# The second full attention takes the form of the first: scaling ahead of transposes, outputs by channel, tiles in pairs

### What is the reference?

```python
q_b = axial_rope(rms_norm(b_q.reshape(b, s, 4, 64), gqa_q_norm_g[l]), ang_row, ang_col)
k_b = axial_rope(rms_norm(b_k.reshape(b, s, 2, 64), gqa_k_norm_g[l]), ang_row, ang_col)
y_b = dense_attention(q_b.reshape(b, s, 2, 2, 64), k_b, b_v.reshape(b, s, 2, 64)).reshape(b, s, 256)
...
def dense_attention(q, k, v):           # for each block of 128 queries
    logits = einsum("bqkgd,bskd->bkgqs", q_blk, k) * scale
    p = softmax(logits, axis=-1)
    return einsum("bkgqs,bskd->bqkgd", p, v)
...
y = concatenate([y_a, y_b, y_c, y_d], axis=-1) * silu(gate_path)
```

### What does the change do?

The second attention's units are ordered by pairs of tiles for each head, `LATER` becomes 1 for it, and it takes the first attention's path: inverse sums on VectorE, scaling on ScalarE and GpSimd ahead of the transposes, halves added by VectorE after ScalarE's move, gating by GpSimd and, for the last four pairs, by VectorE. It uses the third probability buffer (`rope_b`'s place) too. The fold matrix, the fold products, the transposes of outputs and `pair_outputs` are gone. GpSimd's new loop comes after the split of the second merge weight tile.

```diff
-                for st in range(ST):
-                    for h in range(HEADS):
+                for st, h, e in ((a, b, c) for a in range(0, ST, 2) for b in range(HEADS) for c in range(2)):
...
-        LATER = (1, 0)
+        LATER = (1, 1)
...
 # TensorE
-                    if s < b_u0:
-                        pe.wait_ge((first_scaled, second_scaled)[part][l], s + 1)
-                    else:
-                        pe.wait_ge(exp_done[l], s + 1)
+                    pe.wait_ge((first_scaled, second_scaled)[part][l], s + 1)
...
-                        for st in tiles_of(s - 6) if not later else []:
-                            pe.wait_ge(o_freed_dve[l], units[s - 6]["o_count"])
-                            y_transposes(next(y), yn[:, st % 2, :])
...
-                        if not later and paired(s - 4):
-                            pair = (s - 4) // 2
-                            pe.wait_ge(pair_emptied[l], pair + 1)
-                            for e, v in enumerate(pair_units(pair)):
-                                inc(pe.matmul(units[v]["o"], pair_out[:, pair % 2, e * P:(e + 1) * P],
-                                              fold[:, :], start=True, stop=True), pv_done[l])
...
 # ScalarE
-                            if later and begun(s - 2):
+                            if begun(s - 2):
                                 x, c = s - 2, (s - 2) % U_MAX
                                 act.wait_ge(sums_set[l], x + 1)
                                 some = units[x]["prob"][:, 0:HALF]
                                 inc(act.activation(some, some, ACT.Copy, scale=rs[:, c:c + 1]), first_scaled[l])
...
-                                    inc(act.activation(pair_out[:, pair % 2, :], u["product"], ACT.Copy),
-                                        pair_emptied[l])
+                                own, other = product_rows(pair)
+                                inc(act.activation(pair_out[own, pair % 2, :], u["product"][other, :], ACT.Copy),
+                                    pair_emptied[l])
...
 # VectorE
-                        for st in tiles_of(s - 6) if not later else []:
-                            gated(next(y), st)
...
-                        if later and begun(s - 1):
+                        if begun(s - 1):
                             sum_inverse(s - 1)
                         if paired(s - 5):
-                            if later:
-                                pair_added((s - 5) // 2)
-                            else:
-                                pair_outputs(s - 6)
+                            pair_added((s - 5) // 2)
...
 # GpSimd
-                def first_attention_rows(weights):
+                def attention_rows(b, weights):
...
+                    if t == branches[1]["merge_tiles"][1]:
+                        attention_rows(branches[1], iter(()))
```

More of the change, by code:

```diff
@@ L223, in build @@
         ident = sb("ident", [P, P])
-        fold = sb("fold", [P, HD])
         gcol = sb("gcol", [P, KC + 3])
@@ L294, in build @@
         setup_done = sem("setup_done")
-        HALFPOW, NEGATED, MASKED_ROWS, FOLD = 1, 2, 6, 7
+        HALFPOW, NEGATED, MASKED_ROWS = 1, 2, 6
         toep_made = sem("toep_made")
@@ L416, in unit @@
                 u["o"] = ps[:, 6 + s // 2 % 2, (s % 2 + 4) * HD:(s % 2 + 5) * HD]
-                if "q_rest" in more:
-                    u["prob"] = a_probs[s % 3]
+                u["prob"] = a_probs[s % 3]
             o_counts[who] += 1
@@ L453, in build @@
                 u0 = len(units)
-                for st in range(ST):
-                    for h in range(HEADS):
[L456 to L459, removed]
+                for st, h, e in ((a, b, c) for a in range(0, ST, 2) for b in range(HEADS) for c in range(2)):
+                    kv = h // 2
+                    unit(bq_stack[:, h, (st + e) * P:(st + e + 1) * P], bk_stack[:, kv, 0, :], None,
+                         plain_chunks(lambda j: vb[j][:, kv, :]), "dve", st=st + e, head=h,
+                         k_rest=bk_stack[:, kv, 1, :])
                 b["passes"].append(dict(tiles=t, units=(u0, len(units))))
@@ L580, in paired @@
                 return u0 <= s < u1 and s % 2 == 1
-            def tiles_of(s):
-                count, more = divmod(s + 1 - u0, HEADS)
-                return range(count - 1, count) if begun(s) and more == 0 else range(0)
             for s in range(u0, u1 + 6):
-                yield s, begun, paired, tiles_of
-        LATER = (1, 0)
+                yield s, begun, paired
+        LATER = (1, 1)
         def product_rows(pair):
@@ L608, in plan_dense @@
         def plan_dense(b):
-            y = []
             later = LATER[b["n"]]
-            for s, begun, paired, tiles_of in dense_steps(b):
-                if not later:
-                    y += [tgroup("dve") for _ in tiles_of(s - 6)]
+            for s, begun, paired in dense_steps(b):
                 for part, x in ((1, s - 2 - later), (0, s - 1 - later)):
@@ L616, in plan_dense @@
                         units[x]["groups"].append((tgroup("dve"), units[x]["chunks"][4 * part:4 * part + 4]))
-            return y
+            return []
         for b in branches:
@@ L737, in build @@
         c_u1 = branches[2]["passes"][-1]["units"][1]
-        b_u0 = branches[1]["span"][0]
         def values_done(s):
-            return s + 1 - b_u0
+            return s + 1 - c_u0
         pg_unit = [s for s, u in enumerate(units) if u["bias"] is not None for _ in u["groups"]]
@@ L1100, in _ @@
                             inc(ins, tok_used[l])
-                    pe.wait_ge(setup_done, FOLD)
                 else:
@@ L1176, in dense_attention @@
                     u0, u1 = b["span"]
-                    y = iter(b["y"])
                     later = LATER[b["n"]]
-                    for s, begun, paired, tiles_of in dense_steps(b):
-                        for st in tiles_of(s - 6) if not later else []:
-                            pe.wait_ge(o_freed_dve[l], units[s - 6]["o_count"])
-                            y_transposes(next(y), yn[:, st % 2, :])
+                    for s, begun, paired in dense_steps(b):
                         if begun(s):
@@ L1396, in _ @@
                     pe.wait_ge(exp_done[l], b["passes"][-1]["units"][1])
-                    last_y = b["y"][-1] if n else units[u1 - 1]["groups"][-1][0]
+                    last_y = b["y"][-1] if n >= 2 else units[u1 - 1]["groups"][-1][0]
                     pe.wait_ge(t_freed_dve[l], tgroups[last_y][1])
@@ L1526, in exps @@
                         src = u["logits"]
-                        back = 3 if "q_rest" in u else 2
-                        if s - back >= u0:
-                            act.wait_ge(t_ready[l], units[s - back]["groups"][-1][0] + 1)
+                        if s - 3 >= u0:
+                            act.wait_ge(t_ready[l], units[s - 3]["groups"][-1][0] + 1)
                     else:
@@ L1613, in split_high @@
                     for half in halves:
-                        if n == 0:
-                            act.wait_ge(pair_gated[l], (half + 1) * HEADS * 2)
+                        if n < 2:
+                            act.wait_ge(pair_gated[l], n * ST // 2 * HEADS + (half + 1) * HEADS * 2)
                         else:
@@ L1688, in _ @@
                         later = LATER[n]
-                        for s, begun, paired, _ in dense_steps(b):
-                            if later and begun(s - 2):
+                        for s, begun, paired in dense_steps(b):
+                            if begun(s - 2):
                                 x, c = s - 2, (s - 2) % U_MAX
@@ L1702, in _ @@
                                 act.wait_ge(pair_ready[l], pair + 1)
-                                if later:
[L1704 to L1707, removed]
-                                        pair_emptied[l])
-                                else:
-                                    if pair - 2 >= u0 // 2:
-                                        act.wait_ge(pv_done[l], values_done(2 * pair - 3))
-                                    inc(act.activation(pair_out[:, pair % 2, :], u["product"], ACT.Copy),
-                                        pair_emptied[l])
+                                if pair >= 2:
+                                    act.wait_ge(o_freed_dve[l], units[2 * pair - 3]["o_count"])
+                                own, other = product_rows(pair)
+                                inc(act.activation(pair_out[own, pair % 2, :], u["product"][other, :], ACT.Copy),
+                                    pair_emptied[l])
                             if begun(s - 1 - later):
@@ L1843, in _ @@
                                       ALU.add).then_inc(setup_done, 1)
-                if s == 4:
-                    dve.wait_ge(ident_in, 16)
-                    dve.tensor_tensor(fold[:, :], ident[:, 0:HD], ident[:, HD:2 * HD], ALU.add).then_inc(setup_done, 1)
                 if s + 2 < ST:
@@ L1899, in maxima @@
```

(14 more changed lines are left out.)

### Where does the old version spend its time?

One profiled execution on the slowest core, in us unless ns is written; L12 is line 12 of the kernel. 1 busy time (PEld: TensorE's weight loads), 2 busy tenths in 40 slices (PEclk: granted clock), 3 DMA queues, 4 the chain that ended last, 5 costly groups with the idle time before them and its releaser, 6 DMA issues.

```text
span 2714.3 us, 36390 instructions
## 1 busy us (share of the span) xinstructions
PE 2643.2 (97%) x13796; PEld 2217.4 (82%) x13796; DVE 1289.9 (48%) x2701; ACT 1040.5 (38%) x2138; POOL 896.8 (33%) x636
## 2 busy tenths in 40 slices
PE   7999999999999999999999999999999999999998
PEld 5688888878888888888897878888888888888887
DVE  3575375722344365542346734575224443655323
ACT  4385115611344534521225831175024445355111
POOL 2274431024243342133423734200334342322332
PEclk9999999999999999999999999999999999999999
DMA  4100111021111231111420011100211213211122
GB/s 152 57 9 19 49 45 30 1 55 43 44 47 44 67 92 40 39 39 43 159 69 15 9 38 49 41 15 1 70 40 43 54 43 79 81 39 30 49 101 93
DMA packets 201415, 138.02 MB, mean 51 GB/s; under 512 B 20968, under 2 KB 187496, under 8 KB 201208
## 3 DMA queue, kind: packets, MB, share of 16 engines
q1 hardware_dynamic: 187420, 129.21, 16.7%
q10 hardware_dynamic: 13824, 6.49, 0.8%
HBM read 120.77 MB, written 19.10 MB: 52 GB/s over the span
## 4 chain that ended last, share of the span: by engine, by line
PE 88%; DVE 5%; ACT 4%; issue 2%; DMA 1%; SPq 1%; POOL 1%; ACTq 0%; POOLq 0%; DVEq 0%
PE ps L961 24%; PE ps L924 10%; PE ps L926 10%; PE ps L925 10%; PE ps L1206 5%; PE ps L1145 4%; PE ps L1171 3%; PE ps L1027 3%; PE ps L1029 3%; PE ps L1028 3%; PE ps L1119 3%; PE ps L1120 2%; PE ps L1130 2%; ACT prob L1541 1%; PE ps L1451 1%
## 5 line engine op out<-in xcount | busy, mean ns | idle before, releaser
L2369 POOL CAST wh<-wraw 128x1024 fp32r<-128x1024 f32 (+3 forms) x148 | 168.1, 1136 | 1540.4 <-PE ps L926 758.8
L924 PE MATMUL ps<-xh,wh 128*128 128x512 f32 x1072 | 420.2, 392 | 2.2 <-ACT pt_split L1767 2.2
L926 PE MATMUL ps<-xh,wl 128*128 128x512 f32 x1072 | 417.5, 389 | 0.0
L925 PE MATMUL ps<-xl,wh 128*128 128x512 f32 x1072 | 417.1, 389 | 0.0
L2371 POOL TENSOR_TENSOR wl<-wraw,wh 128x1024 fp32r<-128x1024 f32 (+3 forms) x148 | 389.4, 2631 | 11.9
L961 PE MATMUL ps<-xh,wh 128*128 128x512 f32 x912 | 373.7, 410 | 5.0 <-POOL wl L2371 2.3
L961 PE MATMUL ps<-xh,wl 128*128 128x512 f32 x912 | 364.1, 399 | 0.0
L961 PE MATMUL ps<-xl,wh 128*128 128x512 f32 x912 | 363.2, 398 | 0.0
L1596 ACT ACTIVATE gs<-ps 128x512 f32<-128x512 f32 x96 | 57.1, 599 | 518.4 <-PE ps L926 515.1
L924 PEld LDWEIGHTS ps<-xh,wh 128*128 128x128 f32 x1072 | 201.3, 188 | 43.7 <-ACT pt_split L1767 3.0
L926 PEld LDWEIGHTS ps<-xh,wl 128*128 128x128 f32 x1072 | 201.2, 188 | 42.4
(11 more groups left out here) (308 smaller groups left out, 5220.6 us busy)
## 6 DMA issues: line engine op xcount, KB each, us to landing
wraw<-in_w_in_dram SPq DMA_DIRECT2D x128, 512.0 KB, 3.9
acc<-in_x_dram SPq DMA_DIRECT2D x16, 512.0 KB, 6.8
wraw<-in_w_branch_dram SPq DMA_DIRECT2D x64, 128.0 KB, 4.0
wraw<-in_w_out_dram SPq DMA_DIRECT2D x16, 512.0 KB, 3.5
dil_out<-cst ACTq DMA_DIRECT2D x96, 66.0 KB, 1.6
toep<-toep_row SPq DMA_DIRECT2D x16, 256.0 KB
xres<-acc SPq DMA_DIRECT2D x8, 512.0 KB, 2.6
acc<-xres SPq DMA_DIRECT2D x8, 512.0 KB, 7.7
```

The costliest lines, as they stand in the source:

```text
L924: pe.matmul(dst, ah, bh, start=i == 0, stop=False)
L925: pe.matmul(dst, ah, bl, start=False, stop=False)
L926: last = pe.matmul(dst, al, bh, start=False, stop=i == len(ks) - 1)
L2369: inc(pool.tensor_copy(high, raw), w_hi[l])
```

### How fast was the old version?

| | us | share of the span |
|---|---|---|
| median of three runs | 2716.98 | |
| the profiled execution (its span) | 2714.3 | 100% |
| TensorE busy | 2643.2 | 97% |
| VectorE busy | 1289.9 | 48% |
| ScalarE busy | 1040.5 | 38% |
| GpSimd busy | 896.8 | 33% |

### Did it help?

About level: a run takes 0.27% more time than it did.

| | before | after |
|---|---|---|
| median of nine runs each | 2716.48 us (2714.46 to 2717.66) | 2723.21 us (2721.14 to 2724.64) |
| ratio after to before | | 1.0027, 95% interval 1.0019 to 1.0036 |
| the profiled execution's span | 2714.3 us | 2722.8 us |
| product copies in the first layer's second attention: mean distance, which is the time of a pair of units | 6.41 us | 6.77 us |

The kernel became slower by 6.7 us. The ratio with its interval is estimated over the runs and differs a little from the quotient of the medians, which is 1.0025. The last row is counted from the starts of ScalarE's copies of the pairs' products in the timeline: before from 445.47 to 535.22 us in 14 steps, after from 448.17 to 529.38 us in 12.

The account below looks back on a forecast made before the run. TensorE was taken to bound both attentions; 16.6 us saved over 64 units, less 3 us for ScalarE's little slack and zero for the ends, made a saving of about 13 us: 2704 us, between 2698 and 2713.

Parts of the forecast that it names:

- the ends: Ends of the second attention's pipeline: one step longer, but transposing and gating the last outputs falls away; counted as zero.
- What was taken off TensorE: Second attention: the folds (17.7 us over both layers) and its half of the 64 output transposes (12.5 us) go.
- The step that failed: Both attentions: TensorE, busy 19.6 of 20 us, sets the pace; second falls to 2.95 us a unit, saving 16.6 us.
- ScalarE's allowance: Second attention: ScalarE has little slack against 2.95 us, so about 3.0 us a unit; 3 us of the saving goes.
- judged rightly as free: Second attention: GpSimd gets one scaling of 1,566 ns a unit and has nothing else to do there.
- The named way to the other side: Second attention: ScalarE's queue, scaling in series plus waiting, takes 3.3 us a unit; 6 us lost, 2723 us; chance 0.05.

### Why was the prediction wrong?

The prediction was 2704 us, a saving of 13; measured were 2723.21 us, a loss of 6.7 against 2716.48.

**The main cause.** After the change a pair of units in the second attention takes 6.77 us instead of 6.41, since two rings, chains of work that run from one release of a buffer to its next, became longer than a pair was before. They run through the queues of ScalarE and VectorE, where an instruction stands behind those ahead of it. Both start at the transposes behind a pair's value product and end at the subtraction that frees a bank for the next transposes; TensorE's transposes and value product close them. ScalarE's got the scaling (0.7 us), VectorE's got the inverse and the addition of the output's halves (0.15 and 0.42 us, the addition now between the two products). They are of nearly equal length: with VectorE's addition moved behind the rests ScalarE's ring was left, and every pair took 6.67 us; with ScalarE's scaling left out VectorE's was left, and pairs took 6.59 and 6.86 us in turn. The changed kernel's pairs, 6.67 and 6.87, are each time the longer of the two. So neither alone gives the time back: with the scaling left out the kernel took 2719.43 us, with the addition moved 2718.41, with both 2704.26 and pairs of 6.27 us, against 2723.21 for the change. Against their own runs of the kernel before, that is 3.5, 4.8 and 19.6 us better than the change. Over 32 pairs 0.36 us make 11.5 us; as only 6.7 were lost, about 5 were given back outside the steady pairs, where the prediction had counted zero for the ends; this was not taken apart further. In the traces' first layer, the stretch from the second attention's first logits to the third mixer's grew by 3.1 us (252.9 to 256.0), although 16 pairs alone would make 5.8.

**What was taken off TensorE.** That the fold products and output transposes would go was right: 160 instructions fewer. But their time went into waiting: TensorE's busy time in a stretch of 20 us fell from 19.61 to 18.29 us, and fewer units went through in it.

**The step that failed.** "In both attentions TensorE sets the pace", and from that the new pace: the first attention, 3.38 us a unit, less two logit products at 0.217 us, gives 2.95. The first attention was in the same rings as the changed second one. When its two extra products were left out, its pairs fell from 6.93 to 6.77 us, 0.08 us a unit and not 0.43, and the kernel gained 4.8 us, not 28. TensorE's work as the only limit does not fit either: the first attention's pairs have equal products and took 6.83 and 7.03 us in turn, as the changed second attention's take 6.67 and 6.87. So the nearest existing form had shown the new pace all along, to within 0.08 us a unit: its pairs took 6.93 us, 3.47 a unit, and the second attention then took 6.77, 3.38 a unit. (That 3.38 is also the prediction's figure for the first attention is chance: the count of instructions in one stretch of 20 us gave 0.08 too little.) Whether TensorE set the second attention's pace before the change stays open: pairs with a gating took 6.62 us there and the others 6.24, a difference close to the gating's 0.42 us on VectorE, which points to VectorE's queue in the longer ones.

The busy share misled: 19.6 of 20 us is a union of pipelined instructions with modelled ends. The Trainium skill, Perfetto Trace Analysis, section Identifying the Most-Contended Engine, says that the busy share of matmuls is not a good measure of how close a kernel is to roofline. The trace agrees that the share misleads: TensorE, at 19.7 of 20 us in the first attention, lost two of its 22 products a unit, and a pair fell by 0.16 us of 6.93.

**ScalarE's allowance.** The prediction compared 2.82 us of ScalarE's work a unit with 2.95 and gave it 0.05 us for waiting. The amount was right (17.14 of 20 us after, 2.86 us of the 3.33 that a unit took by the same count), the question was wrong: what counts is what stands between one value product and the next in the queue. The order shows it too: with the exponentials put ahead of the scaling, the same work took 2728.85 us, and transposes waited 1.03 us for the scaling. The Trainium skill, PSUM — Partial Sum Buffer, section Engine vs sequencer instructions, calls the queues of ScalarE, VectorE and GpSimd strict FIFO. The traces agree: with ScalarE's scaling left out the high parts were done by 484.13 us, and the rest that needs the first of them began at 484.41, behind the addition in VectorE's queue.

**VectorE was not in the sum at all.** Its busy time hardly changed (16.77 to 16.02 of 20 us), but the old output step (inverse and scaling) fell beside the value product, and the new addition between two of them, where it stood ahead of the rest that TensorE waited for: moving it behind the rests brought every pair to 6.67 us.

**GpSimd** was judged rightly as free: with its scaling left out the kernel took 2723.42 us, no difference.

**The named way to the other side**, ScalarE's queue at 3.3 us a unit and 2723 us, gave the measured time almost exactly, with half of the mechanism and in part by luck: the pace was 3.38 and not 3.3, which would have cost 11 us and not 6, and the 5 us given back elsewhere closed the sum. It was given a chance of 0.05, too little for a path that already ran in the first attention.

### What carries over to other kernels?

A stage that already has the planned form shows its pace, but before something is subtracted from that pace, find the ring that sets it: follow one buffer from its release to its next release through every in-order queue, and count what stands between. Where two rings are of nearly equal length, removing a cost from one shows next to nothing; take both away in one run before either is called harmless. Work that costs nothing beside the long product can cost its full length when it moves between two of them.

### What did the runs show of the hardware?

With the kernel before's gating put later in VectorE's queue, TensorE idled 1.83 us before a group of transposes in the second attention. The granted clock was 0.91 over the stretch from 480 to 500 us, against 1.00 in the same attention of the other runs, so part of it was spent at the lower of the clock's two levels, 1.2 GHz instead of 2.4: behind such a wait two logit products started 0.43 us apart (482.40 and 482.83), against 0.24 (487.06 and 487.30) in the kernel before. After the change, with waits of 0.3 us, it stayed at 1.00 in this stretch, and also with the exponentials ahead of the scaling, where TensorE waited 1.03 us.
